# A hybrid decoder step on eight cores: the parts dealt anew, the branch tree turned round, five weight chunks requested ahead of it

## The edit

The roles are now "four" (64 rows, 512 positions, no request), "three" (64 rows, 384 positions, no request), "many" (88 rows, 128 positions, two requests) and "two" (as before). The cores run, in order from 0: many, three, two, three, two, four, two, four. The group of pages is a property of the role: one page a request for "many" (16 groups), two for the others. "many" has two buffers of scores and sums for its cached units, its score units stand 2.5 chunks apart (3.2 before), and a prompt unit no longer takes a stride of its own. The role is read once on each engine, and the nest is turned so that role 0 falls through every test and any other takes one jump. SyncE asks for the first five weight chunks before it reads the role; the loads of x and of the parameters come after the choice.

```diff
+HEAD = 5
-GP = 2
-GROUPS = NPAGE // GP
+        s.GP = group
+        s.GROUPS = NPAGE // group
+        s.SAMPLE_BUFFERS = 2 if group == 1 else 1
...
         s.SCORE_AFTER = [AT_FIRST + int(every * u) for u in range(s.AT_UNITS)]
+        if not s.HALVES:
+            sampled = [sum(kind != PROMPT for kind, _ in s.AT_ORDER[:u]) for u in range(s.AT_UNITS)]
+            s.SCORE_AFTER = [AT_FIRST + int(every * n) - (kind == PROMPT) for n, (kind, _) in zip(sampled, s.AT_ORDER)]
...
-        return [v for v in range(u) if (s.kind_of(v) == PROMPT) == (s.kind_of(u) == PROMPT)]
+        return [v for v in range(u) if (s.kind_of(v) == PROMPT) == (s.kind_of(u) == PROMPT) and s.buffer(v) == s.buffer(u)]
+    def buffer(s, u):
+        return 0 if s.kind_of(u) == PROMPT else sum(s.kind_of(v) != PROMPT for v in range(u)) % s.SAMPLE_BUFFERS
...
-MANY = 92
-ROLES = [Role("many", MANY, P, 1, False, 3.2, 5, 4, 3, 3), Role("two", 56, 2 * P, 2, True, 2.5, 6, 2, 5, 3),
-         Role("one", 60, 3 * P, 1, True, 2.5, 6, 2, 5, 3), Role("none", 64, 4 * P, 0, True, 5, 6, 2, 5, 3)]
-ROLE_OF = [0, 1, 1, 2, 2, 2, 3, 3]
+ROLES = [Role("four", 64, 4 * P, 0, 2, True, 5, 6, 2, 5, 3), Role("three", 64, 3 * P, 0, 2, True, 5, 6, 2, 5, 3),
+         Role("many", 88, P, 2, 1, False, 2.5, 5, 4, 3, 3), Role("two", 56, 2 * P, 2, 2, True, 2.5, 6, 2, 5, 3)]
+ROLE_OF = [2, 3, 3, 3, 1, 1, 0, 0]
-SEAT = [0, 3, 1, 6, 2, 7, 4, 5]
+SEAT = [0, 4, 1, 5, 2, 6, 3, 7]
...
                     if n == 0:
-                        sp.dma_start(raw(n)[:, 0, :], a["weights"][n][:, 0:COL]).then_inc(first_w_in, 16)
                         load_x(0, slice(1, KC), x_in[0])
-                        sp.dma_start(raw(n)[:, 1, :], a["weights"][n][:, COL:2 * COL]).then_inc(loaded[s.SEM[s.SLOT[n]]], 16)
+                    if n < HEAD:
+                        assert s.SLOT[n] == s.SEM[n] == n and before < 0
                         return
...
-        def by_role(engine, k, first=0):
-            if first == len(ROLES) - 1:
-                by_part[first][k](engine)
-                return
-            with engine.If(engine.value_load(a["role"]) == first):
-                by_part[first][k](engine)
-            with engine.Else():
-                by_role(engine, k, first + 1)
+        def load_head(sp):
+            sp.dma_start(head[0][:, 0, :], a["weights"][0][:, 0:COL]).then_inc(first_w_in, 16)
+            sp.dma_start(head[0][:, 1, :], a["weights"][0][:, COL:2 * COL]).then_inc(loaded[0], 16)
+            for n in range(1, HEAD):
+                sp.dma_start(head[n][:, :, :].rearrange("p k c -> p (k c)"), a["weights"][n]).then_inc(loaded[n], 16)
+        def by_role(engine, k):
+            role = engine.value_load(a["role"])
+            def choose(last):
+                if last == 0:
+                    by_part[0][k](engine)
+                    return
+                with engine.If(role < last):
+                    choose(last - 1)
+                with engine.Else():
+                    by_part[last][k](engine)
+            choose(len(ROLES) - 1)
...
             def _(sp):
+                load_head(sp)
                 by_role(sp, 0)
```

More of the change, by code:

```diff
@@ L131, with __init__ @@
 class Role:
-    def __init__(s, name, own, seq, requests, halves, every, raw, parts, ahead, ahead_v):
+    def __init__(s, name, own, seq, requests, group, halves, every, raw, parts, ahead, ahead_v):
         s.name, s.OWN, s.SEQ, s.REQ = name, own, seq, requests
+        s.GP = group
+        s.GROUPS = NPAGE // group
+        s.SAMPLE_BUFFERS = 2 if group == 1 else 1
         s.NS = NT * requests
@@ L174, in __init__ @@
         s.P_UNITS = PAIRS if s.HALVES else PAIRS // 2
-        prompt, sample = [(PROMPT, i) for i in range(s.P_UNITS)], [(NEW, 0)] + [(CACHE, g) for g in range(GROUPS)]
-        share = len(prompt) / GROUPS
+        prompt, sample = [(PROMPT, i) for i in range(s.P_UNITS)], [(NEW, 0)] + [(CACHE, g) for g in range(s.GROUPS)]
+        share = len(prompt) / s.GROUPS
         s.AT_ORDER = sample[:1] + [u for i, one in enumerate(sample[1:])
@@ L183, in __init__ @@
         s.SCORE_AFTER = [AT_FIRST + int(every * u) for u in range(s.AT_UNITS)]
+        if not s.HALVES:
+            sampled = [sum(kind != PROMPT for kind, _ in s.AT_ORDER[:u]) for u in range(s.AT_UNITS)]
+            s.SCORE_AFTER = [AT_FIRST + int(every * n) - (kind == PROMPT) for n, (kind, _) in zip(sampled, s.AT_ORDER)]
+            assert s.SCORE_AFTER == sorted(set(s.SCORE_AFTER))
         s.APPLY_CACHE = [min([m + 1 for m in s.SCORE_AFTER if m + 1 >= s.SCORE_AFTER[s.AT[CACHE, g]] + APPLY]
-                             + [s.SCORE_AFTER[s.AT[CACHE, g]] + APPLY + 1]) for g in range(GROUPS if s.REQ else 0)]
+                             + [s.SCORE_AFTER[s.AT[CACHE, g]] + APPLY + 1]) for g in range(s.GROUPS if s.REQ else 0)]
         s.HALF_PARTS = s.P_UNITS // 2
@@ L206, in ring @@
         if s.REQ:
-            pages_used = [(scored(CACHE, GROUPS - 1), always)] * 2 * s.REQ + [(s.APPLY_CACHE[-1] + 1, always)] * 2 * s.REQ
+            pages_used = [(scored(CACHE, s.GROUPS - 1), always)] * 2 * s.REQ + [(s.APPLY_CACHE[-1] + 1, always)] * 2 * s.REQ
             page_slots = [(-1, K_END)] * (IN_PAGES + 4 * (s.REQ - 1))
@@ L314, in u_width @@
     def u_width(s, u):
-        return {NEW: s.NS, CACHE: GP * PAGE, PROMPT: s.SEQ if s.HALVES else COL}[s.kind_of(u)]
+        return {NEW: s.NS, CACHE: s.GP * PAGE, PROMPT: s.SEQ if s.HALVES else COL}[s.kind_of(u)]
     def u_rows(s, u):
@@ L375, in prompt_order, with head_slots, __init__ @@
     return (end - 1 - np.arange(TOKENS)) % TOKENS
+def head_slots(nc):
+    return [nc.alloc_sbuf_tensor_at(f"head{i}", [P, KC, COL], F32, offset=-(-nc.sbuf_base // 64) * 64 + CHUNK_BYTES * i)
+            for i in range(HEAD)]
 class Memory:
-    def __init__(self, nc, s):
+    def __init__(self, nc, s, head):
         base = -(-nc.sbuf_base // 64) * 64
@@ L411, in landing @@
             return [(f"raw{i}", chunk, F32) for i in range(count[0] - n, count[0])]
-        held = max(s.REQ, 1) * GP
+        held = max(s.REQ, 1) * s.GP
         pages = [("kc", [P, held, AW], F32), ("vc", [P, held, AW], F32), ("z_p", [P, COL], F32), ("sum_p", [P, COL], F32)]
-        self.raw = run(0, *landing(s.RAW))
+        self.raw = head + run(CHUNK_BYTES * HEAD, *landing(s.RAW)[HEAD:])
+        used[0] = CHUNK_BYTES * s.RAW
         beside_keys, in_values = (landing(s.PAGE_SLOTS), landing(s.NB)) if s.HALVES else ((), ())
@@ L456, in __init__ @@
             (("u_nat", [P, PW], F32), ("u_ext", [P, PT, s.UW], F32), ("win_a", [P, PT, s.UW], F32), ("win_b", [P, PT, s.UW], F32),
-             *[pad("win", s.WIN_PAD)] * (s.WIN_PAD > 0), ("soft", [P, COL], F32), ("z_s", [P, GP * PAGE], F32), ("sum_s", [P, GP * PAGE], F32), ("wT_s", [P, GP * PAGE], F32)),
+             *[pad("win", s.WIN_PAD)] * (s.WIN_PAD > 0), ("soft", [P, COL], F32), *[(f"{name}{i}", [P, s.GP * PAGE], F32) for name in ("z_s", "sum_s") for i in range(s.SAMPLE_BUFFERS)], ("wT_s", [P, s.GP * PAGE], F32)),
             () if s.HALVES else (both("pool_x", PT),), [(f"sq{i}", [P, KC, s.TOK], F32) for i in range(2)], late,
             landing(3) + [pad("soft", 4 * PW + 3 * 4 * PT * s.UW + s.WIN_PAD - 3 * CHUNK_BYTES)] + landing(1) if s.HALVES else [pad("gated", 4 * COL * 4)] + landing(3))
-        (self.u_nat, self.u_ext, self.win_a, self.win_b, *_, self.soft, self.z_s, self.sum_s, self.wT_s) = u_turn
+        (self.u_nat, self.u_ext, self.win_a, self.win_b, *more) = u_turn
+        self.wT_s, self.sum_s, self.z_s = more[-1], more[-1 - s.SAMPLE_BUFFERS:-1], more[-1 - 2 * s.SAMPLE_BUFFERS:-1 - s.SAMPLE_BUFFERS]
+        self.soft = more[-2 - 2 * s.SAMPLE_BUFFERS]
         self.nat, self.hsq, self.silu, self.hid = nats[:-2], nats[-2:], late[0:2], late[2:4]
         under_kT = [("under_kT", [P, PAIRS, s.SEQ], F32)]
-        in_kT = landing(2) if s.HALVES else [pad("sample", 148192 - 148064)] + landing(3)
+        in_kT = landing(2) if s.HALVES else [pad("sample", s.kv_bytes() - 8 * KD * s.ROWS)] + landing(3)
         (self.kT, self.v, self.kTs, self.vs), (self.x_raw,), after, under_v, more_pair, in_kT = region(
@@ L468, in __init__ @@
             (("x_raw", [P, KD, s.TOK], F32),), [both("mix_x", KD), both("h_x", KD)] + (
-                landing(s.kv_slots()) if s.HALVES else [both("o_x", PAIRS)]),
+                landing(s.kv_slots()) if s.HALVES else []),
             [pad("kT", 4 * PAIRS * s.SEQ)] + list(in_values) if s.HALVES else (),
@@ L475, in __init__ @@
         self.mix_x, self.h_x, *late_kv = after
-        self.o_x, self.pool_x = (self.oT, self.pooled) if s.HALVES else (late_kv[0], pool_x[0])
+        self.pool_x = self.pooled if s.HALVES else pool_x[0]
         gates = [("ga", [s.ROWS, D], F32), ("gp", [s.ROWS, D], F32)]
@@ L480, in __init__ @@
         if s.HALVES:
+            self.o_x = self.oT
             first_slots, second_slots = landing(4), landing(s.X_SECOND)
@@ L495, in __init__ @@
         else:
```

(38 more changed lines are left out.)

## What the kernel has to compute

```python
h = rms_norm(x, g) @ w_in                     # 2048 -> q | k | v | u | g_attn | g_pool (8192 columns)
q = rms_norm(q, q_g); k = rms_norm(k, k_g)    # 16 heads x 64
z = q @ k.T * HEAD_DIM ** -0.5 + sb_bias      # prompt: 512 keys; request: 2048 cached + 4 new keys
log_keep = where(causal, log_sigmoid(-z), 0)
after = cumsum(log_keep, reverse=True) - log_keep
a = exp(where(causal, log_sigmoid(z) + after, -inf)); o_attn = a @ v
o_pool = grouped(window_mean(u, (2, 4, 8, 16)) - u) @ w_pool * pool_scale
mixed = sigmoid(g_attn) * (o_attn @ w_attn_proj) + sigmoid(g_pool) * o_pool
h = x + mixed @ w_out
y = h + (silu(gate) * up) @ w_down            # gate | up = rms_norm(h) @ w_gate_up, 2 x 5632 columns
```

## Baseline

| | us |
|---|---|
| three runs | 854.3, 856.56, 859.29 (median 856.56) |
| the profiled execution | 853.72, span of its slowest core (6) 851.9 |
| span of core 0, "many" | 819.7 |
| spans of cores 2 and 4, "two" | 834.7, 834.9 |
| spans of cores 1, 6 and 7, "one" | 840.3, 851.9, 846.9 |
| spans of cores 3 and 5, "none" | 810.9, 818.1 |

### One profiled run, no edit

How to read it: one execution, slowest core, us unless ns; L and a number is a source line. 1 busy time by engine, 2 the same in 40 slices (tenths; PEclk the granted TensorE clock), 3 DMA queues, 4 the chain that set the end, 5 groups by cost and what they waited for, 6 DMA issues and landing times.

```text
span 851.9 us, 7889 instructions; the slowest of 8 cores (810.9 to 851.9 us)
## 1 busy us (share of the span) xinstructions
PE 654.3 (77%) x3095; PEld 247.6 (29%) x3095; DVE 199.2 (23%) x319; ACT 185.5 (22%) x319; POOL 65.7 (8%) x82
## 2 busy tenths in 40 slices
PE   3799999889996998967596766677677776776764
PEld 1356455455543444422131111111111111111110
DVE  0452621645645442152120000000000000000000
ACT  1543421545552442231031010011000100000000
POOL 0550000021231220000000000000000000000000
PEclk9899999989998999979699999999999999999998
DMA  2998996566797999999999999999999999999995
GB/s 73 309 332 285 299 286 226 167 176 238 247 324 261 324 340 318 338 311 344 311 342 326 335 331 341 326 334 331 337 336 334 339 327 344 326 342 324 345 322 185
DMA packets 72270, 256.33 MB, mean 301 GB/s; under 512 B 8281, under 2 KB 10457, under 8 KB 72080
## 3 DMA queue, kind: packets, MB, share of 16 engines
q1 hardware_dynamic: 67184, 238.08, 84.8%
q0 software_dynamic: 5024, 17.49, 6.3%
HBM read 254.41 MB, written 1.17 MB: 300 GB/s over the span
## 4 chain that ended last, share of the span: by engine, by line
DMA 56%; PE 28%; DVE 7%; issue 3%; SPq 2%; ACT 2%; POOL 0%; DVEq 0%; ACTq 0%
DMA one_raw<-weights 46%; PE ps L717 14%; PE ps L797 10%; DMA one_vc<-cache_v,one_index_v 3%; DMA one_x_own<-x_own 3%; DMA one_psc<-pool_scale 2%; DVE one_w_lo L1339 2%; DMA one_x_raw<-xT 2%; PE ps L765 1%; DMA one_kc<-cache_k,one_index_k 1%; SPq L681 1%; PE ps L944 1%; DVE one_nat L1451 1%; ACT one_w_hi L1021 1%; PE ps L883 1%
## 5 line engine op out<-in xcount | busy, mean ns | idle before, releaser
L797 PE MATMUL ps<-one_raw,one_h_x 128*64 128x512 f32 x704 | 188.6, 621 | 77.2 <-DMA one_raw<-weights 77.0
L797 PE MATMUL ps<-one_raw,one_act_x 128*64 128x512 f32 x352 | 96.2, 627 | 40.6 <-DMA one_raw<-weights 40.4
L717 PE MATMUL ps<-one_w_hi,one_xb_hi 128*128 128x512 f32 (+1 forms) x224 | 96.0, 429 | 12.4 <-DVE one_w_lo L1339 11.3
L797 PEld LDWEIGHTS ps<-one_raw,one_h_x 128*64 128x64 f32 x704 | 36.3, 135 | 220.8 <-DMA one_raw<-weights 213.7
L717 PE MATMUL ps<-one_w_hi,one_xb_lo 128*128 128x512 f32 (+1 forms) x224 | 90.1, 402 | 0.0
L717 PE MATMUL ps<-one_w_lo,one_xb_hi 128*128 128x512 f32 (+1 forms) x224 | 90.0, 402 | 0.0
L797 PE MATMUL ps<-one_raw,one_xq 128*64 128x512 f32 x320 | 78.5, 610 | 1.9 <-DMA one_raw<-weights 1.9
L1339 DVE TENSOR_TENSOR one_w_lo<-one_raw,one_w_hi 128x1024 fp32r<-128x1024 f32 x47 | 57.4, 1224 | 61.6 <-ACT one_w_hi L1021 61.5
L1021 ACT CAST one_w_hi<-one_raw 128x1024 fp32r<-128x1024 f32 x47 | 49.0, 1043 | 52.7 <-PE ps L765 32.7
L717 PEld LDWEIGHTS ps<-one_w_hi,one_xb_hi 128*128 128x128 f32 (+1 forms) x224 | 41.8, 187 | 44.5 <-DVE one_w_lo L1339 18.9
L797 PEld LDWEIGHTS ps<-one_raw,one_act_x 128*64 128x64 f32 x352 | 17.7, 136 | 118.3 <-DMA one_raw<-weights 118.3
(11 more groups left out here) (172 smaller groups left out, 458.6 us busy)
## 6 DMA issues: line engine op xcount, KB each, us to landing
one_raw<-weights SPq DMA_DIRECT2D x443, 512.0 KB, 18.6
one_x_raw<-xT SPq DMA_DIRECT2D x7, 388.0 KB, 13.9
one_raw<-weights SPq DMA_DIRECT2D x2, 256.0 KB, 4.8
one_psc<-pool_scale SPq DMA_DIRECT2D x1, 512.0 KB, 17.6
one_x_own<-x_own SPq DMA_DIRECT2D x1, 512.0 KB, 21.3
y<-one_y SPq DMA_DIRECT2D x4, 128.0 KB, 13.2
one_const<-const SPq DMA_DIRECT2D x1, 410.5 KB, 12.4
one_x_raw<-xT SPq DMA_DIRECT2D x2, 194.0 KB, 4.3
```

Of the source, the lines that this page charges most:

```text
L717: mm = nc.tensor.matmul(out, x, w[:, k, :], start=start and i == 0, stop=stop and i == 2)
L797: mm = nc.tensor.matmul(bank(i)[k * s.ROWS:(k + 1) * s.ROWS, :], operand(i)[:, at, 0:s.ROWS], raw(n)[:, k, :], start=j == 0, stop=kt >= BL ...
```

## Expected

Core 0 was taken to bound the kernel: from 819.7 us, its cached-page stretch growing from 141 to 171 us puts its end near 850 us; 2 us between span and time make 852 us, range 833 to 873.

## On the chip

The kernel now needs 8.3% more time.

The kernel takes 926.8 us (median of 4 runs, 925.2 to 934.6) beside 857.9 us before (854.3 to 860.9): ratio 1.0834, 95% interval 1.074 to 1.0927. It is 8% slower. The profiled execution took 934.62 us.

What follows compares the result with a forecast made beforehand.

Steps and rivals of the forecast that it cites:

- core 0 becomes the slowest, with two requests: Whole kernel: core 0, at 819.7 us with one request before, ends near 850 us and last.
- its added bytes are 16.8 MB: Core 0's DMA: the second request adds 16.8 MB, or 50 us at 335 GB/s, partly fitting into idle DMA time.
- a group of pages costs 10.7 us: Core 0's cached-page stretch: sixteen groups at 10.7 us each, 171 us in place of 141.
- one quiet round of 8.8 us: Core 0's cached pages before: score, gather of two pages, next score took 8.8 us between issues when transfers were quiet.
- the strongest way to the other side: Core 0's stretch: gathers keep the loaded latency, 12 us a group, stretch 192 us, kernel 873 us; no separate chance given.
- behind the stretch core 0 keeps its pace: Core 0 after its cached pages: pace unchanged, as TensorE is 95% busy there and DMA full.
- the five weight chunks asked for ahead of the choice, and one jump: Start of the other cores: "two" gains about 5 us, "three" and "four" 8 to 12 us, "three" a little more.

## Afterwards

### Why the prediction was wrong

The forecast was 852 us, 833 to 873, with faster the likelier side; measured were 926.8 us, a ratio of 1.083. The place of the cost was right, the pages of core 0, but the growth of that stretch was 106 us where 30 were forecast, and the wait that made it was not the one that was priced. The main cause: with sixteen rounds of one page and two requests, core 0 worked at the pace of a closed ring over its single buffer of values, 14.6 us a group.

- **That core 0 becomes the slowest, with two requests.** Right. It went from 819.7 to 932.8 us, and the others ended by 849 us.
- **That its added bytes are 16.8 MB.** Near enough: it moved 272.27 MB in place of 255.16, or 17.1 MB more. (The two totals named for the forecast differ by 16.9.)
- **That a group of pages costs 10.7 us, so the stretch grows from 141 to 171 us.** This step failed. It rested on the bandwidth and on one quiet round of 8.8 us, taken between two issues of key gathers, and even the 12 us a group that were named as the strongest way to the other side fell short. Measured: sixteen value products from 193.2 to 412.4 us, 14.6 us a group, and 247.3 us for the stretch. This is the main cause of the outcome: 106 of the 113 us that core 0 lost in its trace.
- **What fills the 14.6 us.** Not bandwidth: the DMA share was 0.60 to 0.75 from 200 to 400 us. It is a closed ring through TensorE, GpSimd and a transfer. One group that took 15.7 us shows it: value product 1.1 us, score of another unit 2.8 us with its wait, issue of two key gathers 2.7 us, issue of the first value gather 1.3 us, then 7.5 us until the page of the second had landed. I priced the round of the keys alone and never wrote down that of the values. The products with the weights did not fill the waits: TensorE was busy 57 to 65% of the time from 200 to 400 us. The clock has a part in it that I had not priced either. The granted clock was 0.69 to 0.77 from 150 to 400 us, where it had been 0.81 to 0.87 from 150 to 300 us before. Between a group at 1.2 GHz and one at 2.4 GHz the product (1.08 and 0.64 us) and the score (1.97 and 1.11 us) differ by 1.3 us. By these rows an estimate of the most it can be is 21 us for sixteen groups.
- **Which parts of it cost what.** With one request on core 0 but sixteen rounds, the stretch was 188.6 us: the new form cost 48 us at equal bytes, or 53 us beside the 135.3 us that the stretch took with the parts and rounds of before under the new head and tree (the five early requests and the turned nest). How much of it is the single page a round, the closer places or the order of the gathers with one request is not shown. The second request added 59 us, 3.7 a round; two more issues of 1.25 us each and a median landing of the values of 8.0 in place of 6.1 us make an estimate of 4.4. And 24 us of the 247.3 went with the order of two gathers: the values asked for before the keys gave a stretch of 223.5 us and a kernel of 888.5 us (ratio 1.0404). That is still 4% slower than before, with landings of keys (20.2%) and of values (18.6%) the largest parts of the chain in the stretch. The kernel as changed, beside its own before, stood at 1.0834 and at 1.0813.
- **That behind the stretch core 0 keeps its pace.** Nearly: 520.4 us for 526.8. It ran at some 331 GB/s up to 770 us and at 416 to 419 from there to 830 us. At 770 us the transfers of core 1, its neighbour, fell from 337 to 68 GB/s, as that core came to its end at 784 us. The Trainium skill, "HBM Reference", section "Specifications (TRN2)", says that the two cores of a pair share their HBM's bandwidth and that one alone reaches about 425 GB/s; the trace agrees, with its 416 to 419. Part of this gain was lost again between 860 and 900 us, where the rate fell to 210 GB/s, for a reason left open; the last stage took 136.6 us, and 122.1 in the kernel without the head.
- **That the five weight chunks asked for ahead of the choice, and one jump, give 5 us to "two" and 8 to 12 us to the parts without requests.** Wrong for "two". The requests ahead delay the choice: the first load of a program on cores 2 and 4 came at 14.7 and 12.5 us, where it had come at 7.3 and 7.5. In the trace they ended at 836.3 and 849.1 us, and at 834.7 and 834.9 us before. With the old parts under the new head and tree their medians were 837.1 and 833.1 us, beside 837.8 and 834.3 before: no gain clear of the scatter. Near in size for "four", which had 803.2 and 803.1 us in the runs with the values first, where "none" had 816.8 and 815.8 on the same chip. Far too small for "three": 784 us, where "none" had taken 811 and 818. With the old parts and the new head and tree the kernel took 848.2 us beside 853.3, ratio 0.9937: a small gain, on the cores of "one", the slowest of before, which had read the role three times and taken two jumps. None of this set the time, as core 0 ended last.
- **The later start of core 0's stretch, 13 us in the trace.** Not forecast, and for the most part a matter of the one profiled execution. Its granted clock was 0.79 to 0.81 from 30 to 150 us, a mix of the 1.2 and 2.4 GHz levels, and a second trace of the same kernel, at 1.00 and 0.97 there, began the stretch at 155.9 us, 4 us later than before.

What stays open is the share of the head in the whole. The kernel as changed stood at ratios of 1.0813 and 1.0834, and without the head at 1.0645 (907.5 us), but with the values gathered first it made no such difference (1.0466 without, 1.0404 with). And the start of core 0's stretch hardly moved with it (155.9 and 165.1 us with the head, 157.1 without).

### What to carry to other kernels

When work is regrouped into more and smaller rounds over a single buffer, write down each closed ring (who frees the buffer, who issues, how long it lands, who reads) and price the longest; the bandwidth bound does not give the time while a ring is longer (10.1 us by bandwidth here, 14.6 measured). An engine that issues for two rings serves them in program order: the issue whose buffer comes free first must stand first, and it has to be looked at again whenever the places of the work are moved. And when parts are dealt anew, the core that receives needs more than slack: its program must have room for the added waits.

### What the runs showed that I had not expected

- With five chunks asked for ahead of it, the longer row of reading one word from memory took 4.03 us instead of 0.84, and the first product of core 0 with weights came at 21.1 us instead of 13.9 us. A head start for bulk data was paid for by the small reads behind it. In a second trace with the head that product came at 20.0 us, and by the stretch of the cached pages core 0 had made it up (it began at 155.9 us, and at 157.1 without the head).
- A gather of one 512 KB page took at least 4.0 us from issue to landing (keys) and 8.0 us in the median for the values of core 0. The Trainium skill, "DMA: Bandwidth & Descriptors", section "Anatomy of one DMA — SWDGE (gpsimd) path", has a fixed part of about 2.0 us and 436 GB/s for such a transfer; an estimate by it is 3.2 us for a page alone. The least time here is 0.8 us above it, and the median, beside the weights, more than twice as long.
- Where TensorE was busy 57 to 78% of the time, between 150 and 400 us, the granted clock of core 0 was 0.69 to 0.77, and it was 1.00 from 500 to 900 us. Single products with the weights took 0.63 us at some places of that stretch and 0.39 us at others.
